# Decoder-layer kernel on eight cores: the head's scaling moved to VectorE, the first modulation moved to TensorE row products

## The chip, the cores and the metric

The kernel runs on the 8 cores of one Trainium2 chip (dies of cores 0 to 3 and 4 to 7). One number counts: device microseconds of the slowest core. Engines are named as the profile does: PE (TensorE matmul), PEld (its weight load), DVE (VectorE), ACT (ScalarE), POOL (GpSimd), SP (the queue that issues all DMAs here).

## The reference

One decoder layer on `x` (1024 tokens x 1024), in float32. What matters here:

```python
mod = jax.nn.silu(c) @ w_ada[l] + b_ada[l]          # 6 vectors of 1024
shift1, scale1, gate1, shift2, scale2, gate2 = split(mod)
h = rms_norm(x, norm_attn[l]) * (1.0 + scale1) + shift1
proj = h @ w_in[l]                                   # q, k, v of the stick-breaking heads, c_q, c_kv, k_rope
...                                                  # two kinds of attention
x = x + gate1 * (mixed @ w_out[l])
h = rms_norm(x, norm_ffn[l]) * (1.0 + scale2) + shift2
x = x + gate2 * ((silu(h @ w_gate[l]) * (h @ w_up[l])) @ w_down[l])
```

## The kernel before

Each core computes keys and values for all 1024 tokens, and queries and everything behind them for its own 128. Products are made in three matmuls (`three`) from a rounded high part and a low part (the rest) of each operand: `hH`, `hL` for the normed and modulated `x`; `WH`, `WL` for weights. ACT makes the high part (`split` on ACT), DVE the low part (`split` on DVE). Every engine's program is written out in order; engines meet only at semaphores, so what stands behind a waiting instruction waits too.

The head, up to the values, goes so:

- `x` comes in eight pieces, four for tokens 0 to 511 (half 0) and four for half 1. ACT squares them, the squares are summed (`sq_sum`), TensorE turns them into sums by token (`token_squares`), POOL takes the root (`inverse_root`), TensorE spreads the roots over all partitions (`spread_roots`), ACT copies them to `bc` (`roots_out`).
- The first modulation (shift1 and scale1, 8 tiles `ada1` of 1 MB, one for each 128 columns `j` of the model): DVE sums 6 of 8 k-tiles into `acc1` by steps of 128x256 (`ada1_steps`), TensorE adds up over the partitions and adds the other two k-tiles in matmuls of one column (`modulation`). DVE then has `mod1` and `a1` (the factor of `x`).
- `x` times the roots is made by POOL (`normed_x`); ACT makes the full `h` and `hH` (`modulated`); the low part is made by DVE in half 0 (`h_low`), by POOL in half 1. POOL also adds up the squares of half 1.
- `keys(hf, kt)` is 12 matmuls of 512 columns for each of 8 `kt`, for half 0 and then for half 1. Between them stand `warm` matmuls whose results nobody reads.
- After the keys come the values (192 matmuls), then the query projection, which TensorE can begin when its banks 0 and 1 have been copied out (`VS`). These copies stand on DVE and ACT behind the whole second modulation.
- The second modulation (the other four vectors, 16 MB): 32 tiles `ada2` of 0.5 MB through 4 slots; `ada2_step(s)` multiplies and adds one on DVE, and SP issues the load of tile s once step s-4 is done (`load_ada2`). DVE begins these steps in the row of its program behind the last `h_low` of half 0.

Of the kernel before, what the change touches and what calls it, by code (L numbers as in the profile page):

```python
# [5 lines left out]
F32 = mybir.dt.float32  # L6
# [58 lines left out]
N_SUMMED = 6  # L65

WARM = 24, 10, 4, 36, 20

WARM_KEYS = 12, 14, 4, 8
# [59 lines left out]
def build(nc, io):  # L129
# [18 lines left out]
    past = at("past", [P, NT], F32, 8.8125)  # L148
    silu_c = at("silu_c", [P, KD], F32, 8.84375)
# [27 lines left out]
    acc1 = [at(f"acc1{s}", [P, 2, P], F32, kb) for s, kb in enumerate((204, 205, 10))]  # L177
# [95 lines left out]
    def pair(b):  # L273
# [5 lines left out]
        ada1_acc mod1_mm mod1_add a1_done hH_done h_done hH_b h_b hL_done hL_b trig_args trig_done masks ada2_acc w_h w_l pe_chunk k_mm k_h k_l q_mm cq_sq  # L279
# [3 lines left out]
        pe_late silu_g t_done t_mm tT_h tT_l y_mm y_done y_out dve act""".split()  # L283
# [65 lines left out]
    def _(sp):  # L349
# [7 lines left out]
        def load_ada1(j):  # L357

            if j >= 4:
                sp.wait_ge(sem["mod1_mm"], j - 3)  # L360
            sp.dma_start(ada1[j % 4][:].rearrange("p k c n -> p (k c n)"), io["ada1"][j]).then_inc(ada1_in[j], 16)

        def load_ada2(s):
            if s >= 4:
                sp.wait_ge(sem["ada2_acc"], s - 3)
            else:

                sp.wait_ge(sem["mod1_mm"], 5 + s // 2)
            sp.dma_start(ada2[s % 4][:], io["ada2"][s]).then_inc(ada2_in[s % 4], 16)
# [81 lines left out]
    def _(pool):  # L451
# [6 lines left out]
        G.memset(nhalf[:], -0.5).then_inc(sem["consts"], 1)  # L458
        pool.wait_ge(sem["consts"], 5)
# [15 lines left out]
        def normed_x(hf, j):  # L475

            c = slice(BANK * hf, BANK * (hf + 1))
            pool.wait_ge(sem["bc_copied"], hf + 1)
            G.tensor_tensor(x_in[:, j, c], x_in[:, j, c], bc[:, c], ALU.mult).then_inc(sem["xr_done"], 1)  # L479

        inverse_root(X_ROW, 4)

        def add_squares(n):

            pool.wait_ge(sem["x_sq"], n + 5)
            if n > 1:
                pool.wait_ge(sem["sq_add_b"], n - 1)
            G.tensor_tensor(sq_sum[:], sq_sum[:], sq[n % 2][:], ALU.add).then_inc(sem["sq_add_b"], 1)

        for j in range(KD):  # L490
            normed_x(0, j)
            if j == 2:
                add_squares(1)
            elif j == 4:
                add_squares(2)
                add_squares(3)
                pool.wait_ge(sem["sq_add_b"], 3)
                G.tensor_tensor(sq_sum[:, 0, :], sq_sum[:, 0, :], sq_sum[:, 1, :], ALU.add).then_inc(sem["sq_add_b"], 1)
        inverse_root(X_ROW, 4, 4)
        for j in range(KD + 3):  # L500
            if j < KD:
                normed_x(1, j)

            if j >= 3:
                pool.wait_ge(sem["h_b"], j - 2)
                G.tensor_tensor(hL[:, j - 3, BANK:S], x_in[:, j - 3, BANK:S], hH[:, j - 3, BANK:S], ALU.subtract).then_inc(sem["hL_b"], 1)  # L506
# [71 lines left out]
    def _(act):  # L578
# [38 lines left out]
        def modulated(hf, j):  # L617

            c = slice(BANK * hf, BANK * (hf + 1))
            act.wait_ge(sem["a1_done"], j + 1)  # L620
            act.wait_ge(sem["xr_done"], KD * hf + j + 1)
            high, full = (sem["hH_b"], sem["h_b"]) if hf else (sem["hH_done"], sem["h_done"])
            A(hH[:, j, c], x_in[:, j, c], ACT.Identity, scale=a1[:, j:j + 1], bias=mod1[:, j:j + 1]).then_inc(high, 1)  # L623
            act.wait_ge(high, j + 1)
            A(x_in[:, j, c], x_in[:, j, c], ACT.Identity, scale=a1[:, j:j + 1], bias=mod1[:, j:j + 1]).then_inc(full, 1)

        for n in range(4):
            squares(n)
        roots_out(0)
        split(0)  # L630
        for j in range(KD):
            modulated(0, j)
            if j == 1:
                squares(4)
                squares(5)
            elif j == 2:
                squares(6)
                squares(7)
            elif j == 3:
                split(1)  # L640
            elif j == 6:
                roots_out(1)
# [256 lines left out]
    def _(dve):  # L899
# [44 lines left out]
        def ada1_steps(j, k0, k1):  # L944

            a = acc1[j % 3]
            for k in range(k0, k1):
                if k == 0:
                    dve.wait_ge(ada1_in[j], 16)
                    if j >= 3:  # L950
                        dve.wait_ge(sem["mod1_mm"], j - 2)
                    V.tensor_scalar(a[:], ada1[j % 4][:, 0, :, :], silu_c[:, 0:1], None, ALU.mult).then_inc(sem["ada1_acc"], 1)
                else:
                    dve.wait_ge(sem["ada1_acc"], N_SUMMED * j + k)
                    V.scalar_tensor_tensor(a[:], ada1[j % 4][:, k, :, :], silu_c[:, k:k + 1], a[:], ALU.mult, ALU.add).then_inc(sem["ada1_acc"], 1)  # L955

        def modulation(j):

            dve.wait_ge(sem["mod1_mm"], j + 1)
            V.tensor_tensor(mod1[:, j:16:8], ps[:, 6 + j % 2, 0:2], cols[:, C_B1 + j:C_B1 + 16:8], ALU.add).then_inc(sem["mod1_add"], 1)  # L960
# [3 lines left out]
        def h_low(j):  # L964
            dve.wait_ge(sem["h_done"], j + 1)
# [944 lines left out]
```

## Time and profile before

| | us |
|---|---|
| median of 3 runs | 433.14 (431.98 to 435.37) |
| the profiled execution | 430.87 |
| its span, first to last instruction, on core 2, the slowest | 429.1 |
| spans of the eight cores, all with nearly the same stretch of 265 to 267 us behind the start of the query projection | 418.9 to 429.1 |
| PE busy, DVE busy, ACT busy, POOL busy | 379.3, 320.5, 216.7, 98.9 |

The profiled execution lies 2.3 us under the median, and 1.8 us of it lie outside the span. Busy shares are averages over stages with different limits, so the stage is read, not the sum.

### The profile page before, as it was taken

How to read it: one execution, taken by the hardware profiler on the slowest of the kernel's cores; microseconds unless marked ns; L12 is line 12 of the kernel's file. 1: busy time of each engine (PE TensorE's matmuls, PEld its weight loads, DVE VectorE, ACT ScalarE, POOL GpSimd, SP SyncE). 2: the span in 40 equal slices, each digit the busy share in tenths (PEclk: the TensorE clock that was granted, in tenths of full speed). 3: DMA queues.
4: the chain of work that ended last, by engine and by line, in shares of the span. 5: the costliest groups of instructions: out<-in, count | busy, mean ns of one | idle time of the engine just before them, and what ended most of it. 6: DMA issues, size and time to landing. Idle time of an engine off the chain costs nothing.

```text
span 429.1 us, 5176 instructions; the slowest of 8 cores (418.9 to 429.1 us)
## 1 busy us (share of the span) xinstructions
PE 379.3 (88%) x2019; PEld 317.7 (74%) x2019; DVE 320.5 (75%) x334; ACT 216.7 (51%) x269; POOL 98.9 (23%) x73
## 2 busy tenths in 40 slices
PE   0798879978899948999989797799988999999996
PEld 0577768756788837998877576788977788888884
DVE  0669995895957674357599969746867988889974
ACT  3133613835300122332676365766686677777860
POOL 1154631997000000200138637140000000000000
PEclk9988569999999986999999969999999999999999
DMA  6999751684388982321020000009299999999961
GB/s 182 339 341 331 239 179 72 198 269 122 97 262 258 312 297 65 115 99 54 26 76 0 0 2 1 2 5 320 118 275 309 340 345 342 343 349 346 338 245 49
DMA packets 16456, 82.18 MB, mean 192 GB/s; under 512 B 2096, under 2 KB 2224, under 8 KB 10032
## 3 DMA queue, kind: packets, MB, share of 16 engines
q1 hardware_dynamic: 16432, 81.86, 58.2%
q8 instruction: 16, 0.26, 0.3%
q14 instruction: 8, 0.07, 0.0%
HBM read 81.33 MB, written 0.52 MB: 191 GB/s over the span
## 4 chain that ended last, share of the span: by engine, by line
PE 50%; DVE 19%; DMA 10%; POOL 7%; issue 7%; ACT 4%; SPq 1%; POOLq 0%; DVEq 0%; ACTq 0%
PE ps L1390 12%; PE ps L1392 12%; PE ps L1391 12%; DMA ada<-ada 7%; POOL hL L506 4%; DVE acc L955 3%; POOL x_in L479 3%; PE ps L1514 3%; PE ps L1386 3%; DVE left L1155 2%; DMA x_in<-xT 2%; DVE beta L1161 2%; PE ps L1398 2%; DVE acc L1008 2%; DMA draw<-gu 2%
## 5 line engine op out<-in xcount | busy, mean ns | idle before, releaser
L911 DVE TENSOR_TENSOR dL<-draw,dH 128x2048 fp32r<-128x2048 f32 x36 | 81.1, 2288 | 10.5 <-ACT dH L595 10.5
L595 ACT ACTIVATE dH<-draw 128x2048 fp32r<-128x2048 f32 x36 | 67.5, 1914 | 6.6 <-DMA draw<-down 5.4
L1008 DVE SCALAR_TENSOR_TENSOR acc<-ada,silu_c,acc 128x1024 f32<-128x1024 f32 x28 | 41.0, 1490 | 14.6 <-DMA ada<-ada 14.6
L1390 PE MATMUL ps<-WH,hH 128*128 128x512 f32 (+1 forms) x128 | 46.6, 364 | 1.1 <-DVE KL L1014 1.1
L585 ACT ACTIVATE WH<-raw 128x2048 fp32r<-128x2048 f32 (+4 forms) x14 | 21.4, 1532 | 46.8 <-DMA raw<-w_q 38.2
L1391 PE MATMUL ps<-WL,hH 128*128 128x512 f32 (+1 forms) x128 | 44.7, 349 | 0.0
L1392 PE MATMUL ps<-WH,hL 128*128 128x512 f32 (+1 forms) x128 | 44.7, 349 | 0.0
L473 POOL TENSOR_TENSOR rms<-ms,nhalf 128x1 f32<-128x1 f32 (+3 forms) x12 | 17.8, 1481 | 109.2 <-DVE ms L923 102.7
L1390 PE MATMUL ps<-dH,h2H 128*128 128x512 f32 x88 | 35.4, 402 | 1.3 <-DVE h2L L1351 1.3
L1392 PE MATMUL ps<-dH,h2L 128*128 128x512 f32 x88 | 34.4, 391 | 0.0
L907 DVE TENSOR_TENSOR WL<-raw,WH 128x2048 fp32r<-128x2048 f32 (+4 forms) x13 | 25.1, 1929 | 12.5 <-ACT WH L585 12.5
L1391 PE MATMUL ps<-dL,h2H 128*128 128x512 f32 x88 | 34.3, 390 | 0.0
L1390 PE MATMUL ps<-hH,WH 128*128 128x512 f32 x64 | 28.5, 446 | 5.6 <-POOL hL L506 4.7
L623 ACT ACTIVATE hH<-x_in,mod,a 128x512 fp32r<-128x512 f32 x16 | 13.0, 812 | 39.0 <-DVE a L962 29.5
L1398 PE MATMUL ps<-mask_own,identb 128*128 128x256 bf16 x132 | 20.2, 318 | 12.8 <-ACT sq L610 12.8
L479 POOL TENSOR_TENSOR x_in<-x_in,bc 128x512 f32<-128x512 f32 x16 | 27.5, 1740 | 10.0 <-ACT bc L615 10.0
L955 DVE SCALAR_TENSOR_TENSOR acc<-ada,silu_c,acc 128x256 f32<-128x256 f32 x40 | 26.9, 672 | 1.3
L1390 PEld LDWEIGHTS ps<-WH,hH 128*128 128x128 f32 x128 | 24.0, 188 | 5.1 <-DVE KL L1014 1.5
L1398 PEld LDWEIGHTS ps<-mask_own,identb 128*128 128x128 bf16 x132 | 14.9, 117 | 17.4 <-issue 14.2
L1392 PE MATMUL ps<-hH,WL 128*128 128x512 f32 x64 | 27.1, 423 | 0.0
L1391 PE MATMUL ps<-hL,WH 128*128 128x512 f32 x64 | 27.0, 422 | 0.0
L1391 PEld LDWEIGHTS ps<-WL,hH 128*128 128x128 f32 x128 | 24.0, 188 | 3.5 <-issue 1.0
(274 smaller groups left out, 898.5 us busy)
## 6 DMA issues: line engine op xcount, KB each, us to landing
draw<-gu SPq DMA_DIRECT2D x22, 1024.0 KB, 12.6
ada<-ada SPq DMA_DIRECT2D x32, 512.0 KB, 6.0
draw<-down SPq DMA_DIRECT2D x11, 1024.0 KB, 14.7
ada<-ada SPq DMA_DIRECT2D x8, 1024.0 KB, 10.1
x_in<-xT SPq DMA_DIRECT2D x8, 512.0 KB, 9.5
draw<-wout SPq DMA_DIRECT2D x4, 1024.0 KB, 10.7
raw<-w_q SPq DMA_DIRECT2D x4, 896.0 KB, 8.6
raw<-w_k SPq DMA_DIRECT2D x2, 1024.0 KB, 13.3
```

The costliest lines, as they stand in the source:

```text
L473: G.tensor_tensor(rms[:, row, at0:at0 + n], ms[:, row, at0:at0 + n], nhalf[:, 0:n], ALU.pow).then_inc(sem["pow_done"], 1)
L479: G.tensor_tensor(x_in[:, j, c], x_in[:, j, c], bc[:, c], ALU.mult).then_inc(sem["xr_done"], 1)
L585: A(WH[s][:, 0:width(i)], raw[s][:, 0:width(i)], ACT.Copy).then_inc(sem["w_h"], 1)
L595: A(late_high(j)[:], draw[j % NR][:], ACT.Copy).then_inc(sem["d_h"], 1)
L907: V.tensor_tensor(WL[s][:, 0:width(i)], raw[s][:, 0:width(i)], WH[s][:, 0:width(i)], ALU.subtract).then_inc(sem["w_l"], 1)
L911: V.tensor_tensor(dL[j % NR][:], draw[j % NR][:], late_high(j)[:], ALU.subtract).then_inc(sem["d_l"], 1)
L955: V.scalar_tensor_tensor(a[:], ada1[j % 4][:, k, :, :], silu_c[:, k:k + 1], a[:], ALU.mult, ALU.add).then_inc(sem["ada1_acc"], 1)
L1008: V.scalar_tensor_tensor(a, ada2[c][:], silu_c[:, k:k + 1], a, ALU.mult, ALU.add).then_inc(sem["ada2_acc"], 1)
L1390: mm(out, lhs[0], rhs[0], start=first, stop=False, skip_group_check=shared)
L1391: mm(out, lhs[0], rhs[1], start=False, stop=False, skip_group_check=shared)
L1392: return mm(out, lhs[1], rhs[0], start=False, stop=last, skip_group_check=shared)
L1398: mm(ps[:, bank, 0:2 * P], identb[:], mask_own[:].rearrange("p k n -> p (k n)"), start=True, stop=True)
```

## The change

- POOL keeps only the roots (and sets a column `per_group` of 1/32).
- `scaled_x` on DVE multiplies `x` by `a1` and the roots in one instruction. ACT then only adds the shift for `hH` (one instruction for each tile, not two). `h_low` on DVE makes the low part in both halves, `add_squares` also goes to DVE.
- The first modulation: `ada1_rows(j)` on TensorE makes eight float32 matmuls with `silu_c`, one column repeated 32 times, as the stationary operand and 256 columns of `ada1` as the moving one, the eight k-tiles spread over four tiles of 32 output partitions, two each. DVE copies the result out (`ada1_row`), and TensorE sums over the partitions with `per_group` (`modulation`).
- Loads: the `ada1` tiles up to 6 go ahead of the `x` pieces of half 1. A load of `ada1` or of the first `ada2` tiles now waits for `ada_mm`.
- DVE's order behind the head: keys' low parts and a weight's split stand before the first `ada2_step`, where ten of them stood before.

```diff
@@ loads on SP
-        load_ada1(1)
-        load_ada1(2)
-        load_x(4)
-        load_x(5)
-        load_ada1(3)
-        load_ada1(4)
-        load_x(6)
-        load_x(7)
+        for j in range(1, 6):
+            load_ada1(j)
         load_early(1)
-        load_ada1(5)
         load_ada1(6)
+        for n in range(4, 8):
+            load_x(n)
         load_ada1(7)
@@ ScalarE
-            A(hH[:, j, c], x_in[:, j, c], ACT.Identity, scale=a1[:, j:j + 1], bias=mod1[:, j:j + 1]).then_inc(high, 1)
-            act.wait_ge(high, j + 1)
-            A(x_in[:, j, c], x_in[:, j, c], ACT.Identity, scale=a1[:, j:j + 1], bias=mod1[:, j:j + 1]).then_inc(full, 1)
+            A(hH[:, j, c], x_in[:, j, c], ACT.Identity, bias=mod1[:, j:j + 1]).then_inc(sem["hH_b"] if hf else sem["hH_done"], 1)
@@ VectorE
+        def ada1_row(j):
+            dve.wait_ge(sem["ada_mm"], j + 1)
+            if j >= 2:
+                dve.wait_ge(sem["mod1_mm"], j - 1)
+            V.tensor_copy(ada_row[j % 2][:], ps[:, 6, 0:2 * P].rearrange("p (c n) -> p c n", c=2)).then_inc(sem["row_out"], 1)
+        def scaled_x(hf, j):
+            c = slice(BANK * hf, BANK * (hf + 1))
+            dve.wait_ge(sem["bc_copied"], hf + 1)
+            dve.wait_ge(sem["a1_done"], j + 1)
+            V.scalar_tensor_tensor(x_in[:, j, c], x_in[:, j, c], a1[:, j:j + 1], bc[:, c], ALU.mult, ALU.mult).then_inc(sem["xr_b"] if hf else sem["xr_done"], 1)
+        def h_low(hf, j):
+            c = slice(BANK * hf, BANK * (hf + 1))
+            high, low_part = (sem["hH_b"], sem["hL_b"]) if hf else (sem["hH_done"], sem["hL_done"])
+            dve.wait_ge(high, j + 1)
+            V.scalar_tensor_tensor(hL[:, j, c], x_in[:, j, c], mod1[:, j:j + 1], hH[:, j, c], ALU.add, ALU.subtract).then_inc(low_part, 1)
@@ VectorE, the loop of half 0 and what follows
+        for j in range(KD):
+            if j + 2 < KD:
+                ada1_row(j + 2)
+            if j + 1 < KD:
+                scaled_x(0, j + 1)
+            h_low(0, j)
+            if j + 2 < KD:
+                modulation(j + 2)
...
-        for s in range(0, 10):
-            ada2_step(s)
-        split(2)
         for n in range(4):
             keys_low(n)
-        split(3)
-        for s in range(10, 12):
+        split(2)
+        for s in range(0, 6):
             ada2_step(s)
@@ TensorE
+        def ada1_rows(j):
+            pe.wait_ge(ada1_in[j], 16)
...
+            for r in range(2):
+                for g in range(4):
+                    k = 2 * g + r
+                    last = mm(ps[32 * g:32 * g + 32, 6, 0:2 * P], silu_c[:, k:k + 1].broadcast_to([P, 32]), ada1[j % 4][:, k, :, :].rearrange("p c n -> p (c n)"), start=(r == 0), stop=(r == 1))
+            last.then_inc(sem["ada_mm"], 1)
@@ TensorE, the loop of half 0
+        warm(WARM[3], 0)
+        for kt in range(KD):
+            if kt + 2 < KD:
+                ada1_rows(kt + 2)
+            keys(0, kt)
+            if kt + 2 < KD:
+                modulation(kt + 2)
             if kt == 5:
+                token_squares(1)
+            elif kt == 6:
                 spread_roots(1)
-            keys(0, kt)
```

DVE in the middle of half 0, before: the six accumulation steps of a tile j stand beside the low part of an earlier one, so DVE works ahead of TensorE by three tiles.

```order
L952 TENSOR_SCALAR acc_95<-ada_89,silu_c 128x256
L955 SCALAR_TENSOR_TENSOR acc_95<-ada_89,silu_c,acc_95 128x256 x5
L960 TENSOR_TENSOR mod_62<-ps,cols 128x2
L962 SCALAR_TENSOR_TENSOR a_63<-mod_62,cols 128x1
L966 TENSOR_TENSOR hL<-x_in,hH 128x512
```

The same place on DVE in the changed program (`x_in<-` is `scaled_x`, `hL<-` is `h_low`, COPY is `ada1_row`):

```order
L910 COPY ada_row_94<-ps 128x256
L924 SCALAR_TENSOR_TENSOR x_in<-x_in,a_64,bc 128x512
L931 SCALAR_TENSOR_TENSOR hL<-x_in,mod_63,hH 128x512
L915 TENSOR_TENSOR mod_63<-ps,cols 128x2
L917 SCALAR_TENSOR_TENSOR a_64<-mod_63,cols 128x1
```

The accumulations are gone; the low part for which TensorE's next keys wait now stands behind the copy of a row that TensorE has only just made.

TensorE at the start of the changed program, up to the first keys:

```order
L1373 MATMUL ps<-mask_own,identb 128x256 x24
L1400 MATMUL ps<-ada_89,silu_c 32x256 x8
L1382 MATMUL ps<-ones,sq_sum 128x1 x4
L1373 MATMUL ps<-mask_own,identb 128x256 x10
L1411 MATMUL ps<-per_group,ada_row_94 128x1 x2
L1388 MATMUL ps<-diag_99,ones 128x512
L1400 MATMUL ps<-ada_90,silu_c 32x256 x8
L1411 MATMUL ps<-per_group,ada_row_95 128x1 x2
L1373 MATMUL ps<-mask_own,identb 128x256 x30
L1400 MATMUL ps<-ada_91,silu_c 32x256 x8
L1365 MATMUL ps<-hH,WH_85 128x512
```

Three sets of row products, two of them with their sums, stand ahead of the first keys; before, one modulation did.

DVE where the first half's work ends, before:

```order
L942 TENSOR_TENSOR diag_100<-ident,rms 128x512
L960 TENSOR_TENSOR mod_62<-ps,cols 128x2
L962 SCALAR_TENSOR_TENSOR a_63<-mod_62,cols 128x1
L966 TENSOR_TENSOR hL<-x_in,hH 128x512 x2
L1005 TENSOR_SCALAR acc_110<-ada_106,silu_c 128x1024
```

and in the changed program:

```order
L924 SCALAR_TENSOR_TENSOR x_in<-x_in,a_64,bc 128x512
L931 SCALAR_TENSOR_TENSOR hL<-x_in,mod_63,hH 128x512 x2
L990 TENSOR_TENSOR KL<-ps,KH 128x512 x4
L868 TENSOR_TENSOR WL_83<-raw_79,WH_87 128x2048
L981 TENSOR_SCALAR acc_110<-ada_106,silu_c 128x1024
```

All of half 1's scaling and low parts (16 instructions, the last three of them shown), four low parts of keys and a split now stand ahead of the first step of the second modulation.

## Rows read from the trace of the kernel before

**Rows 1.** Waits of all engines: total us, times, longest

```profile
PE ps L1514 <- DVE VS L1036: 6.7, 1, 6.7
```

**Rows 2.** Timeline of DVE, second modulation: start, us, engine, line, what

```profile
77.98 6.88 DVE L1005 TENSOR_SCALAR acc<-ada,silu_c 128x1024 f32<-128x1024 f32 x4
...
116.05 4.86 DVE L1008 SCALAR_TENSOR_TENSOR acc<-ada,silu_c,acc 128x1024 f32<-128x1024 f32 x4
...
155.76 3.81 DVE L1008 SCALAR_TENSOR_TENSOR acc<-ada,silu_c,acc 128x1024 f32<-128x1024 f32 x3 [0.41 <-DMA ada<-ada]
...
161.43 2.48 DVE L1036 COPY VS<-ps 128x512 f32<-128x512 f32 x4
```

**Rows 3.** Timeline of SP's queue, two stretches

```profile
98.23 0.33 SPq L369 DMA_DIRECT2D ada<-ada  x1
...
112.57 6.31 SPq L369 DMA_DIRECT2D ada<-ada  x4
```

**Rows 4.** Stretches: busy us by engine, clock, DMA share, GB/s

```profile
112.57:158.30 45.73, 41.80 (x184) 33.96 (x182) 31.26 (x27) 5.11 (x3) 0.00 (x0) 0.99 0.88 272
20.00:40.00 20.00, 17.63 (x108) 14.07 (x109) 14.99 (x26) 7.55 (x8) 7.51 (x5) 0.87 0.99 335
```

**Rows 5.** Timeline of DVE, operations used as prices

```profile
37.62 6.42 DVE L955 SCALAR_TENSOR_TENSOR acc<-ada,silu_c,acc 128x256 f32<-128x256 f32 x5
...
44.61 2.57 DVE L955 SCALAR_TENSOR_TENSOR acc<-ada,silu_c,acc 128x256 f32<-128x256 f32 x5
...
105.79 2.49 DVE L1014 TENSOR_TENSOR KL<-ps,KH 128x512 fp32r<-128x512 f32 x4 [1.81 <-ACT KH L651]
```

**Rows 6.** The chain that ended last, its start: start, us, what

```profile
17.96 0.80 PE ps L1407 x8
...
19.03 1.21 POOL rms L473
20.26 0.70 DVE diag L942
21.00 1.97 PE ps L1413 x2
...
25.02 0.46 PE ps L1424 x4
25.51 0.17 DVE mod L960
25.70 0.51 DVE a L962
26.21 2.20 DVE WL L907
```

**Rows 7.** The same chain, float32 matmuls of 512 columns

```profile
193.29 0.86 PE ps L1527 x2
```

**Rows 8.** Timeline of PE: warm matmuls, first and sixth keys, last 12 matmuls, values

```profile
18.61 1.25 PE L1398 MATMUL ps<-mask_own,identb 128*128 128x256 bf16 x10
...
25.33 4.09 PE L1398 MATMUL ps<-mask_own,identb 128*128 128x256 bf16 x36
30.14 0.49 PE L1390 MATMUL ps<-hH,WH 128*128 128x512 f32 x1 [0.72 <-DVE hL L966]
...
73.68 0.80 PE L1390 MATMUL ps<-hH,WH 128*128 128x512 f32 x1
...
107.68 0.39 PE L1390 MATMUL ps<-hH,WH 128*128 128x512 f32 x1
...
110.40 0.39 PE L1390 MATMUL ps<-WH,hH 128*128 128x512 f32 x1
```

**Rows 9.** Stretches again: keys of half 0, keys of half 1

```profile
51.30:56.00 4.70, 4.70 (x13) 3.52 (x14) 4.59 (x4) 1.60 (x1) 4.62 (x4) 0.58 1.00 254
90.50:94.94 4.44, 3.01 (x13) 2.18 (x13) 4.44 (x3) 1.63 (x2) 4.44 (x3) 1.00 0.87 243
```

**Rows 10.** Timeline of ACT: roots copied out, half 1

```profile
74.28 0.60 ACT L615 ACTIVATE bc<-ps 128x512 f32<-128x512 f32 x1 [2.19 <-PE ps L1413]
```

More of the change, by code:

```diff
@@ L176, in build @@
     x_in = at("x_in", [P, KD, S], F32, 124)
[L177 removed]
+    ada_row = [at(f"ada_row{s}", [P, 2, P], F32, kb) for s, kb in enumerate((204, 205))]
     sq = [at(f"sq{s}", [P, 2, BANK], F32, 188 + 4 * s) for s in range(2)]
@@ L968, in _ @@
         dve.wait_ge(sem["silu_done"], 1)
-        ada1_steps(0, 0, 2)
+        ada1_row(0)
+        modulation(0)
         token_means(0)
-        ada1_steps(0, 2, 4)
         roots_diagonal(0)
-        ada1_steps(0, 4, N_SUMMED)
-        modulation(0)
+        ada1_row(1)
         split(0)
-        h_low(0)
-        ada1_steps(1, 0, N_SUMMED)
-        ada1_steps(2, 0, N_SUMMED // 2)
         modulation(1)
-        ada1_steps(2, N_SUMMED // 2, N_SUMMED)
-        h_low(1)
-        ada1_steps(3, 0, N_SUMMED)
@@ L984, in _ @@
-        modulation(2)
-        ada1_steps(4, 0, N_SUMMED)
-        for j in range(2, KD):
-            if j < KD - 1:
-                modulation(j + 1)
-            h_low(j)
-            if j == 3:
+        scaled_x(0, 0)
+        for j in range(KD):
[6 more added lines that the diff above has]
+                modulation(j + 2)
+            if j == 2:
                 split(1)
@@ L999, in ada2_step @@
+        roots_diagonal(1)
+        scaled_x(1, 0)
+        for j in range(KD):
+            if j + 1 < KD:
+                scaled_x(1, j + 1)
+            h_low(1, j)
         def ada2_step(s):
@@ L1025, in _ @@
             keys_low(n)
-        for s in range(12, N_ADA2):
+        for s in range(6, N_ADA2):
             ada2_step(s)
-            if s == 21:
+            if s == 12:
+                split(3)
+            elif s == 22:
                 split(4)
@@ L1413, in spread_roots @@
             mm(ps[:, 5, :], ones[:], diag[hf][:].rearrange("p t n -> p (t n)"), start=True, stop=True).then_inc(sem["bc_mm"], 1)
-        def modulation(j):
-            if j >= 2:
-                pe.wait_ge(sem["a1_done"], j - 1)
-            pe.wait_ge(sem["ada1_acc"], N_SUMMED * (j + 1))
+        def ada1_rows(j):
+            pe.wait_ge(ada1_in[j], 16)
+            if j == 0:
+                pe.wait_ge(sem["silu_done"], 1)
+            else:
+                pe.wait_ge(sem["row_out"], j)
+            for r in range(2):
[3 more added lines that the diff above has]
+            last.then_inc(sem["ada_mm"], 1)
+        def modulation(j):
+            if j:
+                pe.wait_ge(sem["a1_done"], j)
+            else:
+                pe.wait_ge(sem["group_share"], 1)
+            pe.wait_ge(sem["row_out"], j + 1)
             for c in range(2):
-                out = ps[:, 6 + j % 2, c:c + 1]
-                mm(out, acc1[j % 3][:, c, :], ones[:, 0:1], start=(c == 0), stop=False, skip_group_check=True)
-                for k in range(N_SUMMED, KD):
-                    last = mm(out, ada1[j % 4][:, k, c, :], silu_c[:, k:k + 1], start=False, stop=(k == KD - 1), skip_group_check=True)
+                last = mm(ps[:, 7, c:c + 1], ada_row[j % 2][:, c, :], per_group[:], start=(c == 0), stop=True, skip_group_check=True)
             last.then_inc(sem["mod1_mm"], 1)
@@ L1438, in keys @@
                 last.then_inc(sem["pe_chunk"], 1)
+        ada1_rows(0)
         token_squares(0)
-        warm(WARM[1])
+        warm(WARM[1], 0)
+        modulation(0)
         spread_roots(0)
-        warm(WARM[2])
-        modulation(0)
-        warm(WARM[3])
-        keys(0, 0)
+        ada1_rows(1)
         modulation(1)
-        warm(WARM_KEYS[0], 5)
-        modulation(2)
-        keys(0, 1)
-        modulation(3)
-        warm(WARM_KEYS[1], 5)
-        for kt in range(2, KD):
-            if kt == 3:
-                warm(WARM_KEYS[2], 5)
-            elif kt == 4:
-                token_squares(1)
-                warm(WARM_KEYS[3], 5)
-            if kt < KD - 2:
+        warm(WARM[3], 0)
[4 more added lines that the diff above has]
+            if kt + 2 < KD:
                 modulation(kt + 2)
             if kt == 5:
+                token_squares(1)
+            elif kt == 6:
                 spread_roots(1)
-            keys(0, kt)
         pe.wait_ge(sem["a1_done"], KD)
```

88 lines of the change are left out of this document (28 added, 60 removed).

## The prediction

> **What bounds the kernel now.** I read the waits first, for the last thing TensorE waits long for before the tail, then followed that wait back through DVE, SP's queue and the head. TensorE stands 6.7 us before the query projection [rows 1]. The wait names the copies of the values, but these stand on DVE behind the second modulation: its last three steps begin at 155.76, the last of them ends at 159.6, a split of 2.0 us follows, and the copies begin at 161.43 [rows 2]. So the start of the query projection is set by the 32 steps of the second modulation, the first of which begins at 77.98. From there on every core needs 265 to 267 us to its end, whatever the head took, so what moves this start moves the time.
>
> What paces these 32 steps? After 112.57, when SP goes on loading, DVE's steps wait for their tiles, and the DMA engines are busy for 0.88 of the stretch at 272 GB/s [rows 3, 4]. The stream is thus bound by its loads. It has one hole: SP issues one tile at 98.23 and the next at 112.57, 14.3 us later [rows 3], as DVE is then busy with splits and keys' low parts. The loads can't run ahead by more than four tiles, so the stream starts when DVE starts its first step. The values were begun at 110.40 [rows 8] and were not what was late.
>
> The question for the change is therefore when DVE begins the first step of the second modulation, and how many holes the stream then has.
>
> **The change, up to the first keys.** TensorE ends its first warm matmuls at 17.96 [rows 6]. Unknown is the length R of one set of row products (eight float32 matmuls of 256 columns in four tiles of 32 output partitions). The trace has a float32 matmul of 512 columns as two records that take 0.86 us together at full clock [rows 7], so one record of 256 columns takes 0.215, and eight matmuls are 16 records. One after the other: 3.44 us. All four tiles side by side: 0.86. I take that the two records of one matmul follow each other in the same tile, and that only the second can run beside the first record of the next matmul; then 16 records need 9 steps, 1.94 us. That is nearer to the lower end, and no row decides it.
>
> TensorE and DVE now run one chain: row products 1.94 (19.9), token sums 0.80 (20.7) [rows 6], ten warm matmuls 1.25 (21.95) [rows 8], four short records for the sum over partitions 0.46 (22.4), DVE's `mod` and `a` 0.17 and 0.51 (23.1), the mean like `mod` 0.17, POOL's root 1.21, the diagonal 0.70 (25.2) [rows 6]. The spreading took 1.97 at the head's half clock and costs 0.86 at full clock [rows 6, 7]; I take 1.4 (26.6). Second row products 1.94 (28.55), copy 0.4 (one 128x512 copy is 0.62 [rows 2]), sum 0.46 and 30 warm matmuls at 4.09/36 = 0.114 each, 3.4 (32.8) [rows 8]; DVE's split of 2.20 [rows 6] is hidden under these. Third row products 1.94 (34.75), then copy, `scaled_x`, `h_low`. These two have no row in this form. Steps of one kind take 0.51 each for 128x256 [rows 5] and 1.215 for 128x1024 [rows 2], so 0.75 for 128x512; bounds are the 0.62 of a plain subtraction [rows 5] and 1.28, the same op at 256 columns when POOL works beside it (6.42/5) [rows 5]. POOL is now idle, so 0.75. With 0.1 for handing over, 2.0 us. First keys at 36.8, where they stood at 30.14 [rows 8]: **6.6 us later**.
>
> **The keys of half 0.** The new order makes a ring of TensorE and DVE. The low part for keys kt stands on DVE behind the copy of row kt+2, TensorE makes that row only just ahead of keys kt, and that after keys kt-1. Nothing in the ring overlaps: 0.46 (sum) + 1.94 (rows) + 2.0 (DVE) + keys 2.73 = 7.1 us. The 2.73 is a burst of 12 matmuls without a wait, 107.68 to 110.40 [rows 8]. ACT's single instruction runs one turn ahead and is hidden; so are `add_squares(1)` and all but 0.6 us of the second split. Five turns and 0.6 bring keys 5 to 73.1, and they began at 73.68 [rows 8]. So the faster modulation gives back what the longer start took: **no change here**.
>
> **The end of half 0.** Keys 5 (2.73), sum 0.46, DVE's `mod` and `a` 0.34, and then squares of half 1, which TensorE's next instruction waits for: two additions of 1024 columns and one of 512 at 0.62 for each 512, 3.1 us, POOL's work before (79.7). `scaled_x` and `h_low` 1.5 (81.2), keys 6 2.73, under which mean, root and diagonal are hidden (2.1 us), spreading 0.86, copy 0.60 [rows 10]: roots of half 1 at 85.5. Before it was 74.9 [rows 10]: **10.6 us later**.
>
> **Half 1 and the start of the second modulation.** Before, POOL scaled and DVE went to its steps at once, 3.1 us behind that copy. Now 16 instructions of 0.75 come first (97.5), then ACT's and DVE's parts of four keys, 3.1 (100.6) [rows 5], then a split 2.20 [rows 6]: first step at 102.8. Before 77.98: **24.8 us later**. The keys of half 1 are no longer slowed by POOL (4.44 us a turn with 3.0 of work [rows 9], now 2.73), so they end at 87.8 + 21.9 = 109.7 and the values begin as before, at about 110.
>
> **The stream.** Before, from first step to the start of the last: 158.3 - 78.0 = 80.3 us. The hole of 14.3 goes, the first step is 0.9 shorter without POOL, and a hole of some 2.5 stays where DVE makes the other four keys' low parts: 67.6. Last step at 102.8 + 67.6 = 170.4, **12.1 us later** than 158.3. By bytes: 28 tiles of 0.524 MB and three query chunks of 0.918 MB are 17.4 MB, at 272 GB/s 64 us, which agrees. Splits of values' second weight stand on DVE behind step 12, about 130 us, just before TensorE wants them. The loads of `ada1` and `x` that change places are all in by 50 us (14.9 MB at 335 GB/s [rows 4]) and hidden.
>
> **Clock.** In half 0 before, a burst of keys took 4.70 us at a mean clock of 0.58; in half 1 the clock stayed at 1.00 with TensorE busy 3.0 of 4.44 us [rows 9]. The ring has it busy 5.1 of 7.1 with one pause of 2.0 and 0.5 us of short matmuls, between the two cases. A whole turn at 1.2 GHz would cost 4.8 us more. I take 2 us for it in all on the slowest core. Sum: 430.9 + 12.1 + 2 = 445.0 by the profiled execution, which lay 2.3 under the median; against the median **447**.
>
> A rule of the skill bears on R. The Trainium skill, TensorEngine Tiling, Key Properties, says that different tiles can load weights and multiply in parallel. The Trainium skill, TensorE: Matmul & The Clock Gate, Part 3, gives 2.38 times for three column tiles; an estimate from that page is 3.44/2.38 = 1.45 us for R, and the sum would be 443. No row before shows a column tile.
>
> **Rivals.** (1) All four tiles side by side. R is 0.86, and eight sets (three ahead of the first keys, five in the turns) save 1.08 each, 8.6 us: with full clock 433.1 + 12.1 - 8.6 = 437, near no change. For it speaks that four outputs lie on separate partitions; against it that each float32 matmul is two records. The Trainium skill, TensorEngine Tiling, states up to 4 times.
> (2) The tiles run one after the other: eight times 1.5 us more, 459. Or the clock stays halved through the five turns: 24 us more, about 469. For the first nothing speaks but that no row shows the form; for the second the bursts of half 0.
> (3) Faster than before: the stream is not bound by its loads but by DVE's work beside POOL. Then, with POOL quiet and no large hole, its 17.4 MB go at the head's 335 GB/s [rows 4] in 52 us instead of 64, and with R at 0.86 also 8.6 us are saved: 433.1 + 12.1 - 12 - 8.6 = 425. It decides once the first step begins before 90.7 (158.3 - 67.6) or the stream is that much shorter. Against it: in 112 to 158 us POOL was already idle and the rate was 272.
> (4) The modulation is not made faster by the new order: DVE's six steps of 2.6 us a tile [rows 5] were beside the keys, and the row, its copy and its sum now stand between them, so a turn may be as long as one before (43.5 us for five, 8.7 each [rows 8]). Five times 1.6 us more: 455.
>
> **Chances.** Forecast, 440 to 452: 0.47. Rival 1, half of it under the bound: 0.17. Rivals 2 and 4: 0.26. Rival 3: 0.10. A change of under 1% can't be told from none by such runs. Over 1% faster 0.10; within 1% 0.14 (half of rival 1 and the edge of the forecast); slower 0.76. The range takes in rival 1's better side and the serial tiles, 435 to 463; outside are rival 3 and the halved clock.
>
> **What would show it.** The first step of the second modulation near 103 us, SP's loads then without a hole of over 4 us, the values done by about 155 and TensorE idle for 15 us or more before the query projection: right. First keys near 37, turns of 7.1 us, one set of row products near 1.9. Wrong if the first step begins before 91, if the last one is done less than 60 us after it, or if TensorE does not wait ahead of the queries.

## The result and the profile after

The changed kernel took 445.49 us (median of 4 runs, 442.93 to 447.12) where the kernel before took 432.75 in the same comparison (4 runs, 431.98 to 435.37): ratio 1.028, 95% interval [1.021, 1.035]. It is slower by 12.7 us. The forecast was 447. The profiled execution took 444.86 us, with a span of 443.1 on core 0, the slowest; that of the kernel before took 430.87. Now and then the cores of one die run at a lower granted clock and an execution gets some per cent longer: ratios, and the times called "like for like" below, leave such executions out.

I read the waits first, as before [rows 1]. The long wait ahead of the query projection has grown from 6.7 to 17.4 us, and the wait of the new ring (TensorE for a low part) and that of the stream (DVE for its tiles) stand beside it (engine, line, waited for: total us, times, longest):

```profile
PE ps L1495 <- DVE VS L1011: 17.4, 1, 17.4
PE ps L1365 <- DVE hL L931: 13.0, 6, 3.3
DVE acc L984 <- DMA ada<-ada: 19.4, 12, 4.8
```

The first is again the end of the second modulation. DVE's timeline shows its first steps, its last three and the copies that [rows 2] showed at 77.98, 155.76 and 161.43:

```profile
101.39 2.48 DVE L990 TENSOR_TENSOR KL<-ps,KH 128x512 fp32r<-128x512 f32 x4 [1.53 <-ACT KH L612]
103.80 2.28 DVE L868 TENSOR_TENSOR WL<-raw,WH 128x2048 fp32r<-128x2048 f32 x1
106.00 2.73 DVE L981 TENSOR_SCALAR acc<-ada,silu_c 128x1024 f32<-128x1024 f32 x4
...
168.00 3.82 DVE L984 SCALAR_TENSOR_TENSOR acc<-ada,silu_c,acc 128x1024 f32<-128x1024 f32 x3 [0.63 <-DMA ada<-ada]
171.74 2.02 DVE L868 TENSOR_TENSOR WL<-raw,WH 128x1792 fp32r<-128x1792 f32 x1
173.68 2.48 DVE L1011 COPY VS<-ps 128x512 f32<-128x512 f32 x4
```

The steps start 28.0 us later than before and the last one 12.2 us later (170.5, against 158.3; this is core 0 against core 2, the slowest of each). Between them lie 64.5 us, where 80.3 lay before.

TensorE's timeline up to the last keys of half 0 shows how the head got there; it answers [rows 8]. Left out are the other records of each burst of 12 matmuls:

```profile
18.02 1.07 PE L1400 MATMUL ps<-ada,silu_c 128*32 128x256 f32 x16
19.02 1.05 PE L1382 MATMUL ps<-ones,sq_sum 128*128 128x1 f32 x8
...
25.17 1.94 PE L1400 MATMUL ps<-ada,silu_c 128*32 128x256 f32 x16
27.74 0.99 PE L1411 MATMUL ps<-per_group,ada_row 128*128 128x1 f32 x4 [0.64 <-DVE ada_row L910]
28.59 4.83 PE L1373 MATMUL ps<-mask_own,identb 128*128 128x256 bf16 x30
33.35 1.07 PE L1400 MATMUL ps<-ada,silu_c 128*32 128x256 f32 x16
36.29 0.50 PE L1365 MATMUL ps<-hH,WH 128*128 128x512 f32 x1 [1.87 <-DVE hL L931]
...
39.57 1.07 PE L1400 MATMUL ps<-ada,silu_c 128*32 128x256 f32 x16
42.51 0.50 PE L1365 MATMUL ps<-hH,WH 128*128 128x512 f32 x1 [1.87 <-DVE hL L931]
...
48.74 0.79 PE L1365 MATMUL ps<-hH,WH 128*128 128x512 f32 x1 [1.87 <-DVE hL L931]
...
57.89 0.50 PE L1365 MATMUL ps<-hH,WH 128*128 128x512 f32 x1 [3.31 <-DVE hL L931]
...
73.84 0.50 PE L1365 MATMUL ps<-hH,WH 128*128 128x512 f32 x1 [2.24 <-DVE hL L931]
...
80.85 1.87 PE L1382 MATMUL ps<-ones,sq_sum 128*128 128x1 f32 x8 [3.65 <-DVE sq_sum L965]
82.58 0.77 PE L1365 MATMUL ps<-hH,WH 128*128 128x512 f32 x1
```

One set of row products takes 1.00 us (18.02 to 19.02), not 1.94; the set at 25.17 took 1.94 as TensorE was then at 1.2 GHz (granted clock 0.50 from 25.17 to 27.11). The stretches of three bursts, of the values and of the stream, in the columns of [rows 4, 9], show the clock and the loads:

```profile
36.29:39.14 2.85, 2.85 (x12) 2.36 (x13) 0.00 (x0) 0.04 (x1) 0.00 (x0) 1.00 1.04 325
48.74:53.08 4.34, 4.34 (x12) 3.45 (x13) 0.00 (x0) 0.04 (x1) 0.00 (x0) 0.63 1.01 306
82.58:87.04 4.46, 4.46 (x13) 3.54 (x14) 1.51 (x3) 0.00 (x0) 1.45 (x1) 0.61 0.00 0
112.50:157.00 44.50, 44.49 (x195) 36.16 (x194) 32.61 (x28) 4.61 (x4) 0.00 (x0) 1.00 0.91 288
106.80:170.50 63.70, 50.21 (x221) 40.89 (x219) 44.17 (x37) 7.50 (x7) 0.00 (x0) 0.93 0.92 288
```

A burst of keys takes 2.85 us at full clock and 4.34 where the mean granted clock is 0.63. The page's row of DMA over the 40 slices shows what the rest of the head costs: from 66 to 100 us the DMA engines hardly work, since the loads wait for DVE's first steps:

```profile
DMA  7999940022989993520120000007459999999951
GB/s 187 341 325 306 320 151 1 0 96 46 276 295 260 333 294 157 173 95 1 53 94 2 1 0 1 2 0 245 186 168 314 323 352 345 338 346 340 363 241 47
```

ACT's copy of the roots of half 1, at 74.28 before [rows 10], stands 13.8 us later:

```profile
88.10 0.60 ACT L580 ACTIVATE bc<-ps 128x512 f32<-128x512 f32 x1 [5.89 <-PE ps L1388]
```

### The profile page after: what moved, and what is told of

The parts are those of the page before. It is cut to its first block, busy times and chain, and to the rows that moved or that the text cites. A ratio compares the mean times of both kernels' runs of the same rounds, so it can differ in the third digit from the quotient of the medians.

```text
span 443.1 us, 5165 instructions; the slowest of 8 cores (432.7 to 443.1 us)
## 1 busy us (share of the span) xinstructions
PE 375.5 (85%) x2035; PEld 311.4 (70%) x2035; DVE 299.3 (68%) x322; ACT 203.0 (46%) x253; POOL 47.3 (11%) x46
## 4 chain that ended last, share of the span: by engine, by line
PE 56%; DVE 19%; DMA 13%; issue 7%; ACT 3%; SPq 1%; POOL 0%; POOLq 0%; DVEq 0%; ACTq 0%
PE ps L1365 13%; PE ps L1366 13%; PE ps L1367 12%; DMA ada<-ada 10%; PE ps L1361 4%; PE ps L1495 3%; DVE acc L984 3%; PE ps L1373 2%; PE ps L1630 2%; DVE left L1130 2%; DMA x_in<-xT 2%; DVE hL L931 2%; PE ps L1400 2%; DMA draw<-gu 1%; DVE beta L1136 1%
## 5 line engine op out<-in xcount | busy, mean ns | idle before, releaser
L984 DVE SCALAR_TENSOR_TENSOR acc<-ada,silu_c,acc 128x1024 f32<-128x1024 f32 x28 | 35.4, 1283 | 19.5 <-DMA ada<-ada 19.4
L586 ACT ACTIVATE hH<-x_in,mod 128x512 fp32r<-128x512 f32 x16 | 11.5, 722 | 44.1 <-DVE x_in L924 44.1
L868 DVE TENSOR_TENSOR WL<-raw,WH 128x2048 fp32r<-128x2048 f32 (+4 forms) x13 | 24.1, 1854 | 8.4 <-ACT WH L550 8.4
L1365 PEld LDWEIGHTS ps<-hH,WH 128*128 128x128 f32 x64 | 13.5, 211 | 19.6 <-DVE hL L931 15.9
L1367 PEld LDWEIGHTS ps<-WH,hL 128*128 128x128 f32 x128 | 24.0, 188 | 2.5
L1373 PE MATMUL ps<-mask_own,identb 128*128 128x256 bf16 x84 | 13.6, 335 | 12.9 <-ACT sq L575 12.9
L1373 PEld LDWEIGHTS ps<-mask_own,identb 128*128 128x128 bf16 x84 | 10.0, 122 | 15.7 <-issue 12.9
## 6 DMA issues: line engine op xcount, KB each, us to landing
draw<-down SPq DMA_DIRECT2D x11, 1024.0 KB, 14.6
```

The costliest lines, as they stand in the source:

```text
L868: V.tensor_tensor(WL[s][:, 0:width(i)], raw[s][:, 0:width(i)], WH[s][:, 0:width(i)], ALU.subtract).then_inc(sem["w_l"], 1)
L984: V.scalar_tensor_tensor(a, ada2[c][:], silu_c[:, k:k + 1], a, ALU.mult, ALU.add).then_inc(sem["ada2_acc"], 1)
L1365: mm(out, lhs[0], rhs[0], start=first, stop=False, skip_group_check=shared)
L1367: return mm(out, lhs[1], rhs[0], start=False, stop=last, skip_group_check=shared)
L1373: mm(ps[:, bank, 0:2 * P], identb[:], mask_own[:].rearrange("p k n -> p (k n)"), start=True, stop=True)
```

## The experiments

Eleven runs were made, of nine kernels (e9 and e10 repeat e1 and e4, and the changed kernel ran again), on three chips, each beside the kernel before on the same chip. It took 443.18 us on the chip of e1 to e4, 441.08 (433.04 to 446.14) on that of the changed kernel again and e5 to e7, and 433.44 on that of e8 to e10. On the first of these the granted clock of dense stretches was 0.81 to 0.83 on one die and 0.85 to 0.89 on the other in the profiled executions, where it had been 1.00, and everything behind the second modulation took 278 us instead of 267. So I compare ratios, and within the traces the places of the steps. This table gives means over the eight cores of each profiled execution, read from DVE's timelines (us): first step of the second modulation, start of the last one, the stream between them, and from the copies of the values to the end; then the median time of all executions and the ratio to the kernel before on the same chip (for e2 and e4 the plain quotient).

| kernel | first step | last step | stream | copies to end | time | ratio to before |
|---|---|---|---|---|---|---|
| before | 77.6 | 155.5 | 77.8 | 266.6 | 432.75 | 1 |
| after | 105.4 | 167.7 | 62.3 | 267.0 | 445.49 | 1.028 |
| after, again | 105.5 | 168.8 | 63.4 | 267.6 | 444.56 | 1.013 |
| e1, steps in half 1 | 90.5 | 164.2 | 73.7 | 278.6 | 452.28 | 1.020 |
| e2, one wide tile | 124.4 | 187.8 | 63.4 | 277.9 | 475.43 | 1.073 |
| e3, low part ahead | 90.8 | 152.9 | 62.1 | 278.1 | 442.55 | 0.997 |
| e4, before, late stream | 100.4 | 162.9 | 62.4 | 278.6 | 451.88 | 1.020 |
| e5, warm matmuls in the ring | 100.8 | 163.9 | 63.1 | 267.0 | 441.28 | 1.006 |
| e6, e1 and e3 | 73.6 | 145.0 | 71.4 | 267.4 | 421.31 | 0.961 |
| e7, e6 and squares ahead | 68.5 | 140.4 | 71.9 | 267.4 | 416.89 | 0.951 |
| e8, e7 and warm matmuls | 74.5 | 146.5 | 71.9 | 267.1 | 422.50 | 0.974 |
| e9, e1 again | 90.8 | 163.3 | 72.5 | 267.7 | 441.04 | 1.015 |
| e10, e4 again | 100.4 | 161.7 | 61.2 | 267.3 | 441.54 | 1.017 |

The four ratios of the second chip (after again, e5, e6, e7) are some 1% too low to be held against the others: these kernels took as long behind the copies as on the chip of the first comparison (267), and the changed kernel was as fast as there (444.56 and 445.49), but the kernel before lay higher. Against the 432.75 of the first comparison, and like for like (443.43, 441.07, 421.31 and 416.10 us), they would be 1.025, 1.019, 0.974 and 0.962. These four are estimates across chips.

**e2, one wide tile.** Is R small because the four tiles run side by side?

```diff
-                last = mm(ps[32 * g:32 * g + 32, 6, 0:2 * P], silu_c[:, k:k + 1].broadcast_to([P, 32]), ...
+                last = mm(ps[:, 6, 0:2 * P], silu_c[:, k:k + 1].broadcast_to([P, P]), ...
-            G.memset(per_group[:], 1.0 / 32)
+            G.memset(per_group[:], 1.0 / P)
```

> The changed kernel with the row products as eight matmuls of 128 output partitions each, one after the other, in place of four tiles of 32 (the 1/32 becomes 1/128, the result is the same). If the four tiles run side by side, as 1.07 us for 16 records in the profile suggests: a set takes 3.4 us at full clock, each turn of half 0 gets 2.4 us longer, eight sets 19 us, time about 464 or a little less as the clock stays up. If they do not: under 1 us for each set and a time within 5 us of 445.

It took 475.43 us (one execution), 32 us over the kernel before on its chip, where the changed kernel's ratio makes 12: 20 us for the wide tile, where I expected 19. TensorE's timeline on core 1 has the price:

```profile
17.79 3.62 PE L1398 MATMUL ps<-ada,silu_c 128*128 128x256 f32 x16
21.25 0.95 PE L1382 MATMUL ps<-ones,sq_sum 128*128 128x1 f32 x8
```

Sixteen records one after the other take 3.46 us (17.79 to 21.25), those in four tiles 1.00. That the four tiles work at the same time, and are not merely faster one by one, stands in the changed kernel's own timeline, asked from 18.0 to 18.1 us alone: four records have started by then, where e2 starts one in each 0.216 us.

```profile
18.02 0.42 PE L1400 MATMUL ps<-ada,silu_c 128*32 128x256 f32 x4
```

The tiles are side by side, both records of a float32 matmul included.

**e1 and e9, the stream's steps in half 1.** What is the late place of the first steps in DVE's order worth?

```diff
             h_low(1, j)
+            ada2_step(j)
...
-        for s in range(0, 6):
-            ada2_step(s)
```

> The changed kernel, with one step of the second modulation on DVE behind each low part of half 1 (eight steps), and the steps that stood there taken out of the later order. Theory A, the loss comes from the late start of the second modulation's stream: the first step begins near 91.5 us instead of 106.0, the last near 158 instead of 170.5, TensorE's wait ahead of the queries falls from 17.4 to under 5 us, time about 433.5 (12 less). Theory B, the loss comes from the longer head and the ring of half 0 with its half clock: these are untouched, so the time stays at 445 or rises by the 8 to 10 us of DVE work put into half 1.

e1 took 452.28 us, ratio 1.0195 [1.014, 1.025], so a gain of under 1% against the changed kernel and not 12 us. The first step came 14.9 us earlier, but the last one only 3.5. I had two reasons at hand and ran it again to tell them apart.

> The changed kernel with one step of the second modulation behind each low part of half 1, once more, since on its first chip the granted clock of dense stretches was 0.81 and the values ended only 5.6 us ahead of the queries. If the values hid the gain there, then at full clock the last step begins some 12 us earlier than in the changed kernel and the ratio to the kernel before is 0.99 to 1.00. Rival: the 16 us by which the first step is earlier are given back in the stream wherever it runs (more steps of DVE between the low parts, a longer stream), and the ratio stays at 1.015 to 1.02.

e9 took 441.04 us, ratio 1.0153 [1.006, 1.024]: the rival holds. The 14.6 us of an earlier start shrink to 4.4 on the mean core. Cores 4 and 5 were granted only 0.81 in the dense stretch; on the other six, at full clock there, 15.2 us shrink to 5.3. DVE's timeline and two stretches of core 7, granted 1.00 there, tell why:

```profile
88.27 0.75 DVE L974 TENSOR_SCALAR acc<-ada,silu_c 128x1024 f32<-128x1024 f32 x1
88.93 0.75 DVE L924 SCALAR_TENSOR_TENSOR x_in<-x_in,a,bc 128x512 f32<-128x512 f32 x1
89.59 0.75 DVE L931 SCALAR_TENSOR_TENSOR hL<-x_in,mod,hH 128x512 fp32r<-128x512 f32 x1
90.26 0.75 DVE L974 TENSOR_SCALAR acc<-ada,silu_c 128x1024 f32<-128x1024 f32 x1
...
104.31 2.48 DVE L991 TENSOR_TENSOR KL<-ps,KH 128x512 fp32r<-128x512 f32 x4
106.71 2.28 DVE L868 TENSOR_TENSOR WL<-raw,WH 128x2048 fp32r<-128x2048 f32 x1
109.12 2.73 DVE L991 TENSOR_TENSOR KL<-ps,KH 128x512 fp32r<-128x512 f32 x4
```

```profile
88.30:111.80 23.50, 23.35 (x103) 19.36 (x104) 23.37 (x32) 12.41 (x16) 0.00 (x0) 1.00 0.62 200
111.80:158.80 47.00, 42.21 (x187) 34.63 (x185) 34.94 (x28) 5.11 (x3) 0.00 (x0) 1.00 0.92 294
```

In the first 23.5 us DVE is busy throughout and frees only eight tiles, the DMA engines are at 0.62 and 200 GB/s; then they are at 0.92 and 294. DVE's other work does not go away, it only changes places with the steps.

**e3, the low part ahead.** The ring of the forecast, where TensorE waits for a low part that DVE makes only behind the copied row, is cut by making it one tile earlier.

```diff
-        for j in range(KD):
-            if j + 2 < KD:
-                ada1_row(j + 2)
-            if j + 1 < KD:
-                scaled_x(0, j + 1)
-            h_low(0, j)
-            if j + 2 < KD:
-                modulation(j + 2)
+        scaled_x(0, 1)
+        h_low(0, 0)
+        for j in range(KD - 2):
+            ada1_row(j + 2)
+            h_low(0, j + 1)
+            modulation(j + 2)
+            scaled_x(0, j + 2)
...
```

> The changed kernel with DVE's order in half 0 turned: the low part of tile j+1 stands right behind the copy of row j+2 and ahead of the modulation of j+2, and scaling runs two tiles ahead, so TensorE finds the low part ready. If the ring is what makes half 0 long: a turn falls from 6.2 us (up to 9.2 at half clock) to about 4.3, first step of the second modulation near 92 us instead of 106, time about 432. If the turns are bound by something else (DVE's work of 2.3 us a turn is no bound), under 3 us change.

It took 442.55 us (12 runs), ratio 0.9974 [0.9935, 1.0012]: as fast as the kernel before. First and last step are 14.6 and 14.8 us earlier than in the changed kernel. On core 4 TensorE goes from the rows to the keys without a wait:

```profile
38.67 1.07 PE L1399 MATMUL ps<-ada,silu_c 128*32 128x256 f32 x16
39.67 0.50 PE L1364 MATMUL ps<-hH,WH 128*128 128x512 f32 x1
```

That turn is 4.3 us (35.39 to 39.67) instead of 6.2; the later ones on this core, at a clock below 1.00, reach 5.0.

**e4 and e10, the kernel before with the late stream.** This is the other part of the change, alone: only DVE's order behind the head.

```diff
-        for s in range(0, 10):
-            ada2_step(s)
-        split(2)
         for n in range(4):
             keys_low(n)
-        split(3)
-        for s in range(10, 12):
+        split(2)
+        for s in range(0, 6):
             ada2_step(s)
```

> The kernel before with only DVE's later order of the changed one: four low parts of keys and a split ahead of the first step of the second modulation. Head, POOL and TensorE's program are as before. Theory A: first step near 110 us instead of 78, last near 174, time about 449 (16 more), with no other part of the change in it. Theory B: within 1% of 433, since the head is as before.

e4 took 451.88 us against 443.18, 8.7 us more and about half of what I expected.

> The kernel before with the second modulation's steps behind the first four low parts of keys, once more. If the lower clock's values hid half of its cost on the first chip, the ratio is 1.03 to 1.04 at full clock (16 us). Rival: the stream started late is shorter by itself, for it has no hole left, so that the cost is 8 to 9 us anywhere and the ratio 1.02.

e10 took 441.54 us, ratio 1.0172 [1.01, 1.0244]: again the rival. The first step is 22.8 us later, the stream 16.6 us shorter, the last step 6.2 us later. DVE on core 0 waits 18 us for the high parts of the keys before it may go on, and then makes the first four steps in 2.74 us:

```profile
93.86 2.48 DVE L1014 TENSOR_TENSOR KL<-ps,KH 128x512 fp32r<-128x512 f32 x4 [18.08 <-ACT KH L651]
96.27 2.28 DVE L907 TENSOR_TENSOR WL<-raw,WH 128x2048 fp32r<-128x2048 f32 x1
98.46 2.74 DVE L1005 TENSOR_SCALAR acc<-ada,silu_c 128x1024 f32<-128x1024 f32 x4
```

**The changed kernel again and e5, warm matmuls in the ring.** What does the half clock cost? Fourteen short matmuls fill TensorE's wait of each turn.

> The changed kernel itself, unaltered, so that the others of this call have it on their own chip. Both theories expect the ratio to the kernel before that was measured first, 1.021 to 1.035, on a chip that grants 2.4 GHz in the dense stretches; on one that grants 0.81 of it there, the values end later and hide part of the late stream, so 1.015 to 1.03.

It took 444.56 us, ratio 1.0125 [1.0006, 1.0245]. The interval is wide as the kernel before scattered from 433.04 to 446.14 us on that chip; the time itself agrees with the 445.49.

```diff
                 ada1_rows(kt + 2)
+                if kt:
+                    warm(14, 5)
             keys(0, kt)
```

> The changed kernel with 14 warm matmuls behind each set of row products in the five turns kt 1 to 5, where TensorE pauses 1.9 us. If the clock that falls in the turns is a part of the loss: every burst of keys of half 0 at full clock (2.7 us instead of up to 5.2), turns near 6.3 us, first step of the second modulation 3 to 5 us earlier than in the changed kernel, time 0.7 to 1.1% lower. If not: within 0.3% of the changed kernel, or slower as the warm matmuls outlast the pause.

It took 441.28 us (10 runs), ratio 1.0058 [0.9982, 1.0134]. Like for like it is 2.4 us under the changed kernel of the same chip (441.07 and 443.43), and the intervals overlap, so a gain in time is likely but not shown. The trace is plain: the first step is 4.7 us earlier, and on all eight cores each burst of keys 0 to 5 takes 2.8 to 2.9 us. On every core TensorE now waits 0.23 us in three of the five turns, 1.67 in the one with the split and 0.60 in the last. On core 5 it waits 0.23 where it waited 1.87, and the turn is the 6.2 of full clock:

```profile
42.03 0.50 PE L1365 MATMUL ps<-hH,WH 128*128 128x512 f32 x1 [0.23 <-DVE hL L931]
...
48.26 0.50 PE L1365 MATMUL ps<-hH,WH 128*128 128x512 f32 x1 [0.23 <-DVE hL L931]
```

e5 also bears on a part of the change that the description of it does not name: the kernel before had 38 short warm matmuls between the first keys of half 0 (`WARM_KEYS = 12, 14, 4, 8`), and the change took them out. e5 puts 70 in, at other places. What the 38 were worth was not tried; with them the kernel before still had bursts at a mean clock of 0.58 [rows 9].

**e6, e7 and e8, towards a faster kernel.** e6 joins e1 and e3.

> The low part ahead in half 0 and eight steps of the second modulation in half 1, together. First step near 78 us as in the kernel before, 12 to 15 us ahead of the low part alone. Theory A with the values as the next bound: the stream ends near 150 us and the values near 148 (full clock), so the query projection starts some 10 us earlier than in the kernel before: ratio to it 0.975 to 0.985. If the stream is bound by bytes alone and the head's DMA queue in the way: within 1% of the low part alone, ratio 0.995.

It took 421.31 us, ratio 0.961 [0.953, 0.969], better than I expected; by the estimate across chips, 0.974, it is at the edge of what I expected. e7 also puts the squares of half 1, which TensorE waits 3.65 us for at 80.85, ahead of DVE's modulation in turns 4 and 5:

```diff
             h_low(0, j + 1)
+            if j == 4:
+                add_squares(1)
+            elif j == 5:
+                add_squares(2)
+                add_squares(3)
+                ...
             modulation(j + 2)
             scaled_x(0, j + 2)
```

> As e6_both, and the squares of half 1 are added on DVE ahead of the modulations of tiles 6 and 7 instead of behind them, under TensorE's keys. TensorE's wait of 3.7 us for these sums falls to about 1, the roots of half 1 come 2 to 3 us earlier: 0.5% under e6_both if the path still runs through the roots of half 1, nothing if the loads have become the bound.

It took 416.89 us, ratio 0.951 [0.936, 0.966], and beats both kernels. Like for like it is 27.3 us under the changed kernel on the same chip, and 5.2 (1.2%) under e6, where I expected 0.5%. The order in half 0, the steps in half 1 and the squares all moved the first step, and the stream is still the longest wait ahead of the queries (11.4 us on core 1).

> The squares-ahead kernel with the fourteen short matmuls ahead of keys 1 to 5 of half 0 as well. If the clock that the ring loses is a cost still open there (first step of the second modulation some 4 to 5 us earlier with them, as it was in the changed kernel), the ratio to the kernel before falls from 0.951 to about 0.94. Rival: the ring of this kernel already keeps TensorE busy enough (turns of 4.3 to 5 us with 4 us of work), the short matmuls only stand ahead of the keys, 0.6 us a turn, and the ratio is 0.95 to 0.965.

e8 adds e5's warm matmuls to e7: 422.5 us, ratio 0.9735 [0.966, 0.981]. It is worse, by more than the rival said. With the low part ahead TensorE has nothing to wait for in the turns, so there the warm matmuls are only work on the bound, as core 1 shows:

```profile
44.53 1.70 PE L1371 MATMUL ps<-mask_own,identb 128*128 128x256 bf16 x14
45.99 0.47 PE L1363 MATMUL ps<-hH,WH 128*128 128x512 f32 x1
```

Each turn is 5.74 us instead of 4.3, 7.0 us for five. Behind the ring some 2 come back: TensorE waits 0.31 us for the squares instead of 1.75 on core 1, and keys 6 run at full clock (2.8 us, up to 4.4 in e7). The first keys happen to start 1.1 later on the mean core, and so the first step is 6.0 us later. Like for like the time is 5.9 us above e7's (422.03 and 416.10).

## Why the prediction was right, and where its steps were off

The time was forecast 1.5 us too high, and what bounds the kernel was right: the second modulation starts late, its loads run without the large hole, and TensorE waits for its end. But the steps agree less well than their sum does. Against core 0, in the forecast's own order:

| step | forecast | measured |
|---|---|---|
| R, one set of row products | 1.94 | 1.00 at full clock, 1.94 at half |
| first keys | 36.8 | 36.29 |
| a turn of the ring | 7.1 | 6.22 at full clock, 7.5 on average |
| keys 5 | 73.1 | 73.84 |
| roots of half 1 copied out | 85.5 | 88.7 |
| from there to the first step | 17.3 | 17.3 |
| first step | 102.8 | 106.0 |
| stream, first to last step | 67.6 | 64.5 (62.3 on the mean core) |
| last step | 170.4 | 170.5 |
| TensorE's wait ahead of the queries | 15 or more | 17.4 |
| from the copies of the values to the end | 265 to 267 | 269.4 |

**R was mis-sized.** The step that failed is "only the second can run beside the first record of the next matmul". The four tiles run side by side, as rival 1 had it: 1.00 us against its 0.86 (what the other 0.14 are the trace does not say). e2 shows the other end, 3.46, which is the 3.44 worked out for tiles in a row. Eight sets at 0.94 less are 7.5 us. The Trainium skill, TensorEngine Tiling (Array Packing), Key Properties, says that different tiles can load weights and multiply in parallel; this trace agrees, with four records begun in the first 0.1 us. The Trainium skill, TensorE: Matmul & The Clock Gate, Part 3, has 2.38 times for three column tiles; here four give 3.46/1.00 = 3.5 times.

**The clock was mis-sized the other way.** I took 2 us. In the head alone half clock cost some 9.8: 0.94 in the rows at 25.17, 0.4 in the sum and 1.5 in the 30 warm matmuls behind it (4.76 from start to start against 3.27 in e2, where they ran at full clock), 4.6 in the bursts at 48.74, 57.89 and 65.70, 0.8 in the token squares at 80.85 and 1.6 in the burst at 82.58. Before each of these falls TensorE had waited for DVE: 2.4 us ahead of the spreading, 1.87 to 3.31 in the turns, 3.65 ahead of the squares. Not each such wait brought a fall: the bursts at 36.29, 42.51 and 73.84 stayed at full clock behind 1.87, 1.87 and 2.24 us. e5 shows the link by filling 1.6 us of the waits in each turn: the first step is 4.7 us earlier, and the bursts were 4.6 longer.

So rival 1 was right on its mechanism and wrong on its time. Its 8.6 us were there, in 7.5, and a second thing that it left out took them back. The second split of weights, 0.6 us in the forecast, held a turn up by 1.44 (a wait of 3.31 instead of 1.87). Together -7.5 + 9.8 + 0.8 = 3.1 us, of the 3.2 that the roots were late (88.7 against 85.5).

**The stream was right in kind and 3.1 us too long.** I set the hole of 14.3 against one of 2.5 and reckoned 272 GB/s; it went at 288. e10 isolates the term: the same order in the kernel before shortens the stream by 16.6 us. The first four steps took 0.68 us each (2.73 in all) with POOL quiet, against 1.72 (6.88) beside it: 4.2 us less, of which the forecast counted 0.9, for the first step alone. That may be the missing 3.1; no run isolates it. That these 3.1 us cancelled the 3.2 is chance.

**The 2 us for the clock stood at the wrong place.** They were added behind the last step. The clock's loss came ahead of it, and the last step was on time all the same (170.5 against 170.4). What filled the 2 us in the sum is 1.7 in the stretch behind the copies, 269.4 on core 0 against 267.7 on core 2 before; the other seven cores took 265.9 to 267.4 there, so this too is chance. The last 1.5 us of the miss: the profiled execution was taken to lie 2.3 us under the median, and lay 0.6 under.

**The cause, in parts.** Before to after the mean first step is 27.8 us later, and the stream 15.5 us shorter. In e10 the order behind the head alone makes 22.8 and -16.6. That order thus ends the stream 6.2 us later and, put into the kernel before, costs 7 to 9 us of time. The other part is the head: the end of half 0 is later, by the ring and its clock, and DVE makes all low parts of half 1 first. These parts cannot be added: e3 keeps the late order, cuts only the ring, and takes back the whole loss (0.997), as the low parts of half 1 take the place of e10's wait of 18 us. So each of the two is shown to cost time, but a share of the 12.7 us for each is not.

**The other rivals.** (2) The serial tiles are refuted by the 1.00 us of a set and by e2; the half clock held in most of three bursts of the five turns, not in whole turns. (3) The stream did not go at 335 GB/s, and its first step came after 90.7. The point from which that rival decides held well for an unmixed stream: in e3 the first step is at 90.8 and the ratio 0.997. For a mixed one it lies earlier, as e9 has 90.8 too and is 1.5% slower. (4) A turn at full clock is 6.2, and 4.3 in e3, against 8.7 before: the new order does make the modulation faster.

**A theory of mine that fell.** For e1 and e4 I reckoned the stream as a fixed length behind its first step. The runs on another chip, e9 and e10, gave the same ratios within their intervals and ruled out my excuse, the clock. The length is 62 us where the steps stand alone, 72 where eight of them are mixed with low parts, 78 in the order before.

e8's ratio is 2.3 points above e7's, but the 5.9 us between their times are 1.4%: the rest lies in the runs of the kernel before on the two chips.

What stays open: whether row products instead of DVE's accumulations are a gain by themselves was not tried apart, nor were the move of the scaling from POOL to DVE, the new order of the loads and the warm matmuls taken out; e7 says only that the whole can be made a gain.

## What to carry to other kernels

Give a stream of loads its length and its start as two terms, and ask what else the engine that frees its buffers does in between: moving the start earlier by 15 us ended the stream only 4 to 5 us earlier here, because that work moved into the stream. When a product is moved to TensorE, look at the order in which the other engine makes what TensorE waits for next; here making the low part and the scaling one tile earlier was worth 3% and turned a loss into no change, and with the steps and squares moved as well into a gain of 4 to 5%. Filling an engine's waits with idle work to hold its clock brought the next stage 4.7 us forward while those waits were there, and put it 6.0 us back once they were gone.

## What the runs showed of the hardware

- Four tiles of 32 output partitions: 16 records of 128x256 float32 in 1.00 us, against 3.46 in one tile of 128. At half clock they took 1.94.
- DVE beside POOL: a 128x1024 TENSOR_SCALAR in 1.72 us from start to start [rows 2], 0.68 with POOL quiet. POOL's own 128x512 instructions took 1.7 us each beside it (80.88 to 84.27 in the kernel before) and 1.25 with DVE quiet (e10). The Trainium skill, SBUF — State Buffer, Terms, says that DVE and GpSimd share a port pair which one of them holds for a whole instruction while the other is fully blocked. These rows agree in kind: each engine makes one instruction in 1.7 us, a little less than the 1.93 of both one after the other.
- The low part's SCALAR_TENSOR_TENSOR of 128x512 took 0.66 us from start to start with POOL quiet.
- TensorE's granted clock fell with waits of 1.87 us in each turn: 0.63 in the burst at 48.74. It did not fall in every burst behind such a wait: on core 0 it stayed at 1.00 in three of six. With the waits of the five turns filled down to 0.23 us (three), 0.60 and 1.67 (e5) no burst of keys 0 to 5 was slowed on any core.
- One chip granted 0.81 to 0.89 in dense stretches where others granted 1.00, and the same work behind the copies of the values took 278 us there instead of 267.
